# Attention by pairs of heads on tiles of the array side by side, and pools whose products ScalarE evicts and GpSimd multiplies onto the gates

**Profile.** The page is one execution under the profiler, slowest core; times in us unless marked ns, Lnnn a source line. Parts: engine busy times, 40 slices in busy tenths (PEclk is TensorE's granted clock), DMA queues, the critical chain, the costliest instruction groups (busy, mean ns, idle before and its releaser), DMA issues.

```text
span 1607.7 us, 24260 instructions; the slowest of 8 cores (1582.3 to 1607.7 us)
## 1 busy us (share of the span) xinstructions
PE 1385.0 (86%) x7106; PEld 680.1 (42%) x7248; DVE 880.4 (55%) x1287; ACT 759.2 (47%) x1447; POOL 576.7 (36%) x451
## 2 busy tenths in 40 slices
PE   4799787889899997869988898999867889998697
PEld 2344333444344443335554344554323445553243
DVE  2466475432232646748886964653376927652553
ACT  3525525877343364257775651234454631235543
POOL 0163001443463620021002543443543435552726
PEclk9999999999899999989999999999988999999999
DMA  7733105322585111040224659695119898883137
GB/s 207 143 51 60 27 1 102 111 65 68 164 282 105 27 27 27 1 81 1 86 93 152 222 158 205 150 245 134 27 27 271 291 187 192 198 178 73 27 126 267
DMA packets 141614, 195.20 MB, mean 121 GB/s; under 512 B 29120, under 2 KB 104656, under 8 KB 141264
## 3 DMA queue, kind: packets, MB, share of 16 engines
q1 hardware_dynamic: 94272, 157.29, 32.8%
q0 software_dynamic: 47216, 36.35, 16.0%
HBM read 164.93 MB, written 48.23 MB: 133 GB/s over the span
## 4 chain that ended last, share of the span: by engine, by line
PE 56%; DVE 16%; issue 9%; ACT 7%; DMA 6%; SPq 2%; POOL 2%; DVEq 1%; ACTq 0%; POOLq 0%; another core or an unknown queue 0%
PE psd L1046 8%; PE psd L1660 6%; PE psf L1660 6%; PE psd L1233 5%; PE psd L1769 5%; DVE hT L627 4%; PE psf L1046 4%; DVE Y L605 3%; PE psd L1705 2%; PE psd L1044 2%; PE psd L1755 2%; PE psd L1742 2%; DVE hb L772 2%; PE psd L1215 2%; PE psf L326 2%
## 5 line engine op out<-in xcount | busy, mean ns | idle before, releaser
L1046 PE MATMUL psd<-hT,wr 128*128 128x512 bf16 x830 | 196.7, 379 | 3.7 <-ACT Y L1313 2.2
L1215 PE MATMUL psd<-R,Vt 128*128 128x512 bf16 (+3 forms) x308 | 109.8, 356 | 31.7 <-ACT R L1387 29.3
L1387 ACT ACTIVATE R<-psd 128x512 bf16<-128x512 f32 (+3 forms) x214 | 112.3, 537 | 39.0 <-PE psd L1190 21.2
L997 POOL TENSOR_TENSOR gaT<-Y,gaT 128x512 bf16<-128x512 f32 x32 | 38.1, 1191 | 245.0 <-DVE Y L818 245.0
L1046 PEld LDWEIGHTS psd<-hT,wr 128*128 128x128 bf16 x848 | 82.5, 98 | 100.8 <-issue 5.0
L1660 PE MATMUL psd<-hT,wr 128*128 128x512 bf16 x495 | 121.0, 383 | 4.7 <-ACT Vt L336 1.9
L1660 PE MATMUL psf<-hT,wr 128*128 128x512 bf16 x499 | 120.3, 380 | 2.4 <-DVE gbT L1887 1.7
L388 ACT ACTIVATE qkT<-psd 128x1024 bf16<-128x1024 f32 x64 | 65.6, 1024 | 113.7 <-PE psd L1233 61.3
L408 POOL TENSOR_TENSOR Y<-Y 128x1024 f32<-128x1024 f32 x32 | 76.8, 2403 | 106.6 <-DVE Y L402 106.6
L1216 PE MATMUL psd<-R,onesb 128*128 128x512 bf16 (+3 forms) x317 | 112.8, 356 | 2.3 <-ACT R L1387 1.6
L968 POOL TENSOR_TENSOR qkT<-Y 32x512 bf16<-32x512 f32 x64 | 80.6, 1260 | 78.7 <-DVE Y L512 78.5
(11 more groups left out here) (232 smaller groups left out, 3017.3 us busy)
## 6 DMA issues: line engine op xcount, KB each, us to landing
out<-Y SPq DMA_DIRECT2D x32, 512.0 KB, 3.8
out<-qkT SPq DMA_DIRECT2D x32, 512.0 KB, 3.7
Y<-x SPq DMA_DIRECT2D x26, 512.0 KB, 5.9
wr<-e_w_in POOLq DMA_DIRECT2D x12, 1024.0 KB, 10.8
xb<-x SPq DMA_DIRECT2D x22, 512.0 KB, 4.3
Y<-blob_scratch SPq DMA_DIRECT2D x32, 320.0 KB, 5.7
qkT<-x SPq DMA_DIRECT2D x16, 512.0 KB, 6.2
R<-tab_scratch SPq DMA_DIRECT2D x32, 256.0 KB, 5.4
```

What stands on the lines that cost most here:

```text
L1046: ins = e.matmul(psf[4 + n % 3][:], lhsT=w[:, k, m * 128:(m + 1) * 128], rhs=hT[:, k, c * 512:(c + 1) * 512], start=(k == 0), stop=(k == 7))
L1215: e.matmul(psf[2 + hq % 2][:, off:512], lhsT=Vt[:, kt, h * 128:(h + 1) * 128], rhs=PT[n % 3][:, off:512], start=(kt == 0), stop=last)
L1387: e.activation(out=PT[n % 3][:, off:512], in_=(psf[0], psf[1], psf[6])[n % 3][:, off:512], func=AF.Exp, scale=scale).then_inc(a_p, 1)
```

**Starting point.**

| | before |
|---|---|
| time, median of 3 runs | 1608.84 us (1605.07 to 1654.5) |
| profiled execution, its own time | 1609.71 us |
| its span on the slowest core (the others 1582.3 to 1601.5) | 1607.7 us |
| TensorE matmul busy | 1385.0 us (86%) |
| VectorE busy | 880.4 us (55%) |
| ScalarE busy | 759.2 us (47%) |
| GpSimd busy | 576.7 us (36%) |
| chain that ended last, by engine | TensorE 56%, VectorE 16%, issue 9%, ScalarE 7%, DMA 6% |

**Computes.**

```python
def even_mixer(h, w_in, pool_w, pool_scale, w_out):
    z = h @ w_in
    q, k, v, ga, pu, gb = jnp.split(z, [A, 2 * A, 3 * A, 4 * A, 4 * A + POOL_WIDTH], axis=-1)
    ...
    att = moba_attention(q, k, v).reshape(b, s, A) * jax.nn.silu(ga)
    pool = multiscale_pool(pu, pool_w, pool_scale) * jax.nn.silu(gb)
    return jnp.concatenate([att, pool], axis=-1) @ w_out

def moba_attention(q, k, v):
    # each query attends to its own block of 256 keys (causal) and to the 3 earlier blocks
    # whose mean key has the largest product with it
    ...
    p = jax.nn.softmax(sc, axis=-1)
    return p_sel @ v_sel + p_own @ v_own

def multiscale_pool(u, pool_w, pool_scale):
    ...
    for g, w in enumerate((2, 4, 8, 16)):
        outs.append(win / cnt - ug[:, :, g])          # mean of the last w steps, less the step itself
    y = jnp.einsum('bsgc,gcd->bsgd', jnp.stack(outs, axis=2), pool_w).reshape(b, s, POOL_WIDTH)
    return y * pool_scale
```

**Modification.** An item of attention is now a pair of heads, so 80 items per sequence. The scores of the two heads fill the two halves of one double bank, and one exponential covers both. The chosen blocks are added by two products of 32 rows each, at different rows of the array; values and sums are products of 64 columns each, the two heads at different columns of the array, with a permutation of the value columns on the host. Two double banks take scores instead of three single ones. The normalization of the outputs is split over ScalarE or VectorE and GpSimd, in the second sequence without VectorE. In the pools, ScalarE evicts the product and scales it, and GpSimd multiplies it onto the gate.

```diff
-            items = [(qc, h, kt) for qc in range(4) for h in range(4) for kt in range(4 * qc + 4)]
+            items = [(qc, hp, kt) for qc in range(4) for hp in range(2) for kt in range(4 * qc + 4)]
...
-            E, ropeC, Mrow = r8.bf("E", 32, 128), r8.f("ropeC", SEQ)[0:32, :], r8.bf("Mrow", SEQ)
+            E, PT = r8.bf("E", 8, 128), [r8.bf(f"PT{i}", 2, 512) for i in range(3)]
+            ropeC, Mrow = r8.f("ropeC", SEQ)[0:32, :], r8.bf("Mrow", SEQ)
...
+            ev = [Y[:, 2624:3136], Y[:, 3136:3648]]
-            lns, rinv, ot = Y[:, 2048:2560], Y[:, 2560:3072], Y[:, 3072:3584]
+            ot, rinv = Y[:, 2048:3072].rearrange("p (u q) -> p u q", u=2), Y[:, 3072:3584]
...
-            s0 = (40, 78, 106, 135)
+            s0 = (23, 38, 53, 69)
...
 # VectorE, pools
-                    def gate(q):
-                        g, c = pool_at[q]
-                        e.wait_ge(i_pmm, 16 * b + q + 1)
-                        e.wait_ge(i_act, 64 * b + 32 + 2 * q + 2)
-                        e.scalar_tensor_tensor(out=gbT[:, g, c * 512:(c + 1) * 512], in0=psf[2 + q % 2][:], scalar=pscale[:, g:g + 1],
-                                               in1=gbT[:, g, c * 512:(c + 1) * 512], op0=ALU.mult, op1=ALU.mult).then_inc(i_gb, 1)
...
 # VectorE, attention (in the second sequence only setup_dve(), all of layer 1's setup in one row)
-                        e.wait_ge(a_ri, 16 * b + hq + 1)
-                        if hq:
-                            e.wait_ge(a_ga, 16 * b + hq)
-                        e.tensor_tensor(out=ot, in0=psf[2 + hq % 2][:], in1=rinv, op=ALU.mult).then_inc(a_ot, 1)
+                        if kt == 4 * qc + 3:
+                            e.wait_ge(a_pv, n + 1)
+                            e.wait_ge(*((a_ga, 2 * pi) if pi else (i_gp, 16)))
+                            for u in range(2):
+                                e.tensor_tensor(out=ot[:, u, :], in0=psf[4 + u][:], in1=gaT[:, 2 * hp + u, qc * 512:(qc + 1) * 512], op=ALU.mult).then_inc(a_ot, 1)
...
 # GpSimd, pools
+                    for q in range(16):
+                        g, c = pool_at[q]
+                        if q == 15:
+                            e.wait_ge(i_mm, mm + 96)
+                            loadw("wo1", b)
+                        e.wait_ge(i_gb, 16 * b + q + 1)
+                        x = gbT[:, g, c * 512:(c + 1) * 512]
+                        e.tensor_tensor(out=x, in0=ev[q % 2], in1=x, op=ALU.mult).then_inc(i_gp, 1)
...
 # GpSimd, attention
-                    for hq in range(16):
-                        qc, h = hq // 4, hq % 4
-                        e.wait_ge(a_ot, 16 * b + hq + 1)
-                        e.tensor_tensor(out=gaT[:, h, qc * 512:(qc + 1) * 512], in0=ot, in1=gaT[:, h, qc * 512:(qc + 1) * 512], op=ALU.mult).then_inc(a_ga, 1)
+                    for pi in range(8):
+                        qc, hp = pi // 2, pi % 2
+                        g = [gaT[:, 2 * hp + u, qc * 512:(qc + 1) * 512] for u in range(2)]
+                        if b:
+                            for u in range(2):
+                                e.wait_ge(a_ot, 16 + 2 * pi + u + 1)
+                                e.tensor_tensor(out=ot[:, u, :], in0=ot[:, u, :], in1=g[u], op=ALU.mult).then_inc(p_pool, 1)
+                        e.wait_ge(a_ri, 8 * b + pi + 1)
+                        for u in range(2):
+                            e.wait_ge(a_ot, 16 * b + 2 * pi + u + 1)
+                            if b:
+                                e.wait_ge(p_pool, 3 + 2 * pi + u + 1)
+                            e.tensor_tensor(out=g[u], in0=ot[:, u, :], in1=rinv, op=ALU.mult).then_inc(a_ga, 1)
...
 # TensorE, attention
-                        bk = sb[n % 3]
-                        if n >= 3:
-                            e.wait_ge(a_p, oi + n - 2)
-                        elif n == 2:
-                            e.wait_ge(i_act, 64 * (b + 1))
-                        e.matmul(bk[:, off:512], lhsT=qkT[:, 4 + h, kt * 128:(kt + 1) * 128], rhs=qkT[:, h, q0:q1], start=True, stop=False)
-                        ins = e.matmul(bk[:, off:512], lhsT=E[:, 8 * h + kt // 2, :], rhs=Mrow[:, q0:q1], start=False, stop=not diag)
-                        if diag:
-                            ins = e.matmul(bk[:, off:off + 128], lhsT=identb[:], rhs=trineg, start=False, stop=True)
+                        bk = psd[n % 2]
+                        if n >= 2:
+                            e.wait_ge(a_p, oi + n - 1)
+                        for a in range(2):
+                            e.matmul(bk[:, a * 512 + off:a * 512 + 512], lhsT=qkT[:, 4 + 2 * hp + a, kt * 128:(kt + 1) * 128], rhs=qkT[:, 2 * hp + a, q0:q1],
+                                     start=True, stop=False)
+                        if kt >= 4 * qc:
+                            for a in range(2):
+                                e.matmul(bk[:, a * 512 + off:a * 512 + off + 128], lhsT=identb[:], rhs=trineg, start=False, stop=False)
+                        for a in range(2):
+                            h = 2 * hp + a
+                            rows = slice(32 * h, 32 * h + 32)
+                            ins = e.matmul(bk[:, a * 512 + off:a * 512 + 512], lhsT=E[rows, kt // 2, :], rhs=Mrow[rows, q0:q1], start=False, stop=True,
+                                           tile_position=(32 * h, 0))
                         ins.then_inc(a_s, 1)
+                    def values(n):
...
+                        for a in range(2):
+                            e.matmul(psf[6][64 * a:64 * a + 64, off:512], lhsT=onesb[:, 0:64], rhs=PT[n % 3][:, a, off:512], start=first, stop=last,
+                                     tile_position=(0, 64 * a))
+                        for u in range(2):
+                            if first and pi:
+                                e.wait_ge(a_ot, 16 * b + 2 * (pi - 1) + u + 1)
+                            for a in range(2):
+                                c0 = (2 * hp + a) * 128 + 64 * u
+                                ins = e.matmul(psf[4 + u][64 * a:64 * a + 64, off:512], lhsT=Vt[:, kt, c0:c0 + 64], rhs=PT[n % 3][:, a, off:512],
+                                               start=first, stop=last, tile_position=(0, 64 * a))
+                        ins.then_inc(a_pv, 1)
...
-                        e.matmul(psf[2 + hq % 2][:, off:512], lhsT=Vt[:, kt, h * 128:(h + 1) * 128], rhs=PT[n % 3][:, off:512], start=(kt == 0), stop=last)
-                        e.matmul(psf[4 + hq % 2][:, off:512], lhsT=onesb[:], rhs=PT[n % 3][:, off:512], start=(kt == 0), stop=last).then_inc(a_pv, 1)
...
 # ScalarE, pools
+                    def pooled(q):
+                        e.wait_ge(i_pmm, 16 * b + q + 1)
+                        if q >= 2:
+                            e.wait_ge(i_gp, 16 * b + q - 1)
+                        e.activation(out=ev[q % 2], in_=psf[4 if q == 15 else 2 + q % 2][:], func=AF.Copy, scale=pscale[:, pool_at[q][0]:pool_at[q][0] + 1]).then_inc(i_gb, 1)
...
 # ScalarE, attention
-                        e.activation(out=PT[n % 3][:, off:512], in_=(psf[0], psf[1], psf[6])[n % 3][:, off:512], func=AF.Exp, scale=scale).then_inc(a_p, 1)
-                        if kt == 1 and hq:
-                            hq_sum(hq - 1)
-                        elif kt == 2 and b == 0:
-                            stats(1, hq)
+                        e.activation(out=PT[n % 3][:, :, off:512], in_=psd[n % 2][:, :].rearrange("p (a q) -> p a q", a=2)[:, :, off:512],
+                                     func=AF.Exp, scale=scale).then_inc(a_p, 1)
+                        if pi and kt == 0:
+                            sums(pi - 1)
+                        elif pi and kt == 1:
+                            inverse(pi - 1)
                         if b == 1:
                             setup_act(n)
+                        elif n % 5 == 1:
+                            stats(1, n // 5)
```

More of the change, by code:

```diff
@@ L35, in host_consts @@
         for n in range(8):
-            esel[32 * h + n, 8 * h + n, :] = 1.0
+            esel[32 * h + n, n, :] = 1.0
     c["esel"] = esel
@@ L189, in build @@
         n_g, n_sq, n_rt, n_rc, n_hb, n_tr, n_ht = [sem("n_" + k) for k in ("g", "sq", "rt", "rc", "hb", "tr", "ht")]
-        i_c, i_rs, i_cp, i_ms, i_mm, i_act, i_dve, i_rot, i_r2, i_rp, i_qk, i_lv, i_halo, i_pmm, i_gb, i_ch = [
-            sem("i_" + k) for k in ("c", "rs", "cp", "ms", "mm", "act", "dve", "rot", "r2", "rp", "qk", "lv", "halo", "pmm", "gb", "ch")]
+        i_c, i_rs, i_cp, i_gp, i_mm, i_act, i_dve, i_rot, i_r2, i_rp, i_qk, i_lv, i_halo, i_pmm, i_gb, i_ch = [
+            sem("i_" + k) for k in ("c", "rs", "cp", "gp", "mm", "act", "dve", "rot", "r2", "rp", "qk", "lv", "halo", "pmm", "gb", "ch")]
         w_ld = [sem(f"w_ld{i}") for i in range(3)]
@@ L469, in layer0 @@
             at = {}
-            s0 = (40, 78, 106, 135)
-            at_pe = {s0[q] + 3 + 4 * st: (q, st) for q in range(4) for st in range(4)}
```

(152 more changed lines are left out.)

69 lines of the change are left out of this document (15 added, 54 removed).

**After the run.** Run time went up by 3.2%.

The kernel became slower: 1657.91 us in the median, 1608.84 before, a ratio of 1.0324 (95% interval 1.0291 to 1.0357), about 52 us.

What follows compares the result with a forecast made beforehand. It took TensorE to bind the changed pools and VectorE's layer 1 setup the second attention. 1608.8 - 34 - 27 - 29 = 1519, rounded up to 1525 us for what the output stages give back, between 1490 and 1610.

Steps and rivals of the forecast that it cites:

- 34 in the pools: Pools of layer 0, both sequences: taking VectorE's gate off the round trip through TensorE gains 17 us per sequence, 34 us.
- 27 in the first attention: Layer 0's attention, first sequence: six matmuls per pair instead of eight, the stage takes 130 us, a gain of 27.
- 29 in the second: Layer 0's attention, second sequence: VectorE's setup of layer 1 bounds the stage near 140 us, a gain of 29.
- The step that failed: Second attention: VectorE keeps layer 1's setup, about 115 of 126.9 us busy, and bounds the stage near 140 us.
- The prediction's other side: Attention: tiles do not run at once, ten matmuls per pair, each attention some 33 us longer, near 1645 us; slower 0.10.
- changes of tile cost something: Attention on TensorE: switching tiles adds some time to the pairs; no size given.
- six products in place of eight: Attention on TensorE: a pair costs six 512-column matmuls where two items cost eight, scaling about 125 us to 94.
- 17 of VectorE's 25 us per sequence: Pools: of 25 us of VectorE's gates and waits, 17 are gained per sequence, since TensorE's own work then binds.

**Why the prediction was wrong.**

The forecast was 1525 us, faster by 5%, and the kernel became slower by 3.2%. Its three gains exist, though smaller than counted: 16 us of 34 in the pools, 20 of 27 in the first attention and, once the main cause is taken away, 11 of 29 in the second. What turned the sign was not in the sum at all.

**The main cause: a circle of waits in layer 1's setup.** During the second attention the kernel builds the tables of layer 1. The change also rewrote VectorE's order of that setup: each quarter's rotation table is now made up to a quarter later, behind the next quarter's products. The sync engine still issues, for each quarter, the table's store first and the blob's two behind it, so a blob that is ready waits for a table that is late. ScalarE's setup step for the next quarter waits for the blob's store, and stands in the same order as the exponentials: it stood 67.2 us in three waits, and TensorE 72.5 us for its exponentials. VectorE, which has the next table to make, waited in turn 52.8 us for ScalarE's evictions and 20.2 for TensorE's products, and so it went round once per quarter. The stage, from its first score to the first product of the output, took 232.3 us instead of 179.4. With VectorE's old order put back and nothing else, those waits are gone, the stage takes 168.8 us and the kernel 1578.74 us, a ratio of 0.979 to the kernel before; with the blob's stores issued ahead of the table's, and nothing else, ScalarE waits 10.9 us and the kernel takes 1597.12. The late tables cost once more behind the stage: the sync engine issues the output's loads only after the last table's store, and VectorE waits 5.6 us for that store; the second output takes 73.4 us in the changed kernel, 71.7 with the blob's stores first and 59.1 with the tables early. The order is worth 79 us by the medians and 86 by the ratios, and without it the change is a gain of some 34.

**The step that failed.** The prediction said that in the second attention VectorE keeps its setup and bounds the stage near 140 us. It took VectorE's busy time, 115 us and some slack, for the length of the chain, and did not follow what its results release. VectorE was busy 131.84 us, over 250. That is also more than the 115 counted: the same 52 products of its setup took 944 ns on average where they had taken 746, and no run here shows why. Even with the circle gone the stage takes 168.8 us, a gain of 11 and not of 29. VectorE's setup begins 13.9 us into it (the last load of its operands lands only at 669.5 us of the span, and it waits 13.0 us for ScalarE's step behind that) and lasts to the end. And TensorE, to whose own work in this stage the prediction gave no length, is then busy 156.24 of 170 us, and 20.00 of the last 20, so VectorE's busy time alone does not bound it.

**What the diff and the trace of before allowed to be seen.** The new order of the setup stood in the full diff (its cut above leaves it out), with the rotations behind the next quarter's products; the code that it left as it was, the loop of stores with the table first, is in the kernel before. These two places side by side show the circle; the sum of busy times could not.

**Tiles side by side: right, but a term was missing.** The prediction's other side, that products on neighbouring tiles do not run at once and the kernel ends near 1645 us (its terms add up to 1641), is refuted as a mechanism. In the changed kernel the value products start 0.24 us behind the two products for the sums, where one product of 512 columns takes 0.216 (eight in 1.73 us), and the next scores 0.53 us behind the four value products: two run in the time of one. The Trainium skill, "TensorEngine Tiling (Array Packing)", section "Key Properties", says that different tiles can execute in parallel; the trace agrees. But a pair takes 1.62 us where six products would take 1.30. The prediction had said that changes of tile cost something, and given no number: at three changes of about 0.1 us each, the missing 0.32 us per pair is 26 us over 80 pairs, an estimate that gives short pairs the same cost. With the product that adds the chosen blocks put on the full array, one change less and one product more, the pair takes 1.74 us, which is 0.216 - 0.1 more; had the changes been free, it would be 1.84. The same section of the Trainium skill says that a change of tiling mode drains TensorE; the 0.1 us at each change agree with it.

So a pair saves 0.11 us of the 1.73 that two items had taken, and not the 0.43 that six products in place of eight would save. That the first attention still went from 160.7 to 141.0 us, 20 of the 27 counted, is in part luck: TensorE's busy time there fell only from 135.05 to 131.21 us, and the rest is waiting, above all for ScalarE, 19.8 us before and 8.1 after, which its sum did not name. TensorE's waits, 255 to 417 us before and 245 to 387 after (L1387 and L1425 are the exponentials, L1407 the logarithm of the sums):

```profile
PE psd L1215 <- ACT R L1387: 19.8, 17, 3.5
```

```profile
PE psf L1215 <- ACT R L1425: 4.7, 8, 2.6
PE psf L1215 <- ACT Y L1407: 3.4, 5, 0.7
```

**What was given back.** Of those 20 us the first output returns 6.4: from its first product to the next sequence's projections it takes 69.6 us instead of 63.2. The waits of 385 to 456 us:

```profile
DVE Y L402 <- DMA gt<-post_norm_g: 19.9, 1, 19.9
...
PE psd L1258 <- DVE Y L402: 12.5, 1, 12.5
```

The weights of the norm (`gt`) are loaded late: that load is issued behind the last stores of a table that GpSimd builds, of which eight pieces, 10 us, now follow the last pair. VectorE waits 19.9 us for it, and TensorE 12.5 for VectorE.

**The pools: right in kind, half in size.** TensorE binds them now, 44.59 of 47 us busy, and the groups of products that replaced the gate (busy us, mean ns, idle before, releaser) are off its path (L973 is GpSimd's product, L1340 ScalarE's eviction; GpSimd waits for nothing but ScalarE):

```profile
L973 POOL TENSOR_TENSOR gbT<-Y,gbT 128x512 bf16<-128x512 f32 x12 | 14.0, 1168 | 34.3 <-ACT Y L1340 34.3
...
L1340 ACT ACTIVATE Y<-psd,R 128x512 f32<-128x512 f32 x12 | 8.2, 684 | 1.6 <-PE psd L1072 1.6
```

The prediction counted 17 of VectorE's 25 us per sequence. The pools alone gained about 9 per sequence: TensorE had been idle for only 14.5 of the last 61 us, and with the pools' change alone it was still idle for 5.5 of their last 61. The rest of VectorE's 25 us had run beside TensorE's own work.

**Reading the clock.** TensorE's granted clock was 0.80 of 2.4 GHz in the second attention and 0.62 in the first long stand, means over its levels of 1.2 and 2.4 GHz; the pair behind that stand ran at 0.50, the lower level, and took 2.99 us (758.82 to 761.81) instead of 1.62. That is a cost of the stand, not a cause: with VectorE's order put back the same products ran at 0.90. There, too, the first 35 us ran at 0.62, with waits of 2.6 and 2.9 us for ScalarE in them, and the rest at 0.97.

**What stays open.** How much of the changed kernel's loss is the standing and how much the lower clock behind it was not separated. Nor was it tested what binds the second attention once the circle is gone. Layer 1, untouched, took 685.4 us in the profile of before, 693.4 after, and 697.4 with the order put back, each on the slowest core; the medians of all eight cores are 680.8, 683.0 and 686.3, so most of the 12 us belongs to that core, and the rest is not explained.

**What to carry to other kernels.**

Where the order of work on one engine is changed, follow each result to who issues its store or load, and in what order that queue stands: a store that waits in order holds every store behind it, and with them the engine that needs their buffer free. Busy times bound a stage from below only; when engines exchange steps, sum the longest path through their waits. For products on tiles side by side, count the changes of tiling beside the products: here three per pair took back 0.32 of the 0.43 us saved.

**What the runs showed of the hardware.**

Two products of 64 columns on neighbouring halves of the array, reading different data from the same 128 partitions, take the time of one (two in 0.24 us at the high clock, where one over the whole array takes 0.216), and so do two of 32 rows (0.31 us with the change of tiling behind them). Each change between the whole array, halves of its columns and strips of its rows took about 0.1 us (0.54 us from the scores to the next product with a change, 0.44 without).
